# Modulation tiles of the first block's mixers on GpSimd, and the forget gate's two terms in one product

**Trace summary.** How to read it: one execution, slowest core, us unless ns; L and a number is a source line. 1 busy time by engine, 2 the same in 40 slices (tenths; PEclk the granted TensorE clock), 3 DMA queues, 4 the chain that set the end, 5 groups by cost and what they waited for, 6 DMA issues and landing times.

```text
span 2293.1 us, 31930 instructions
## 1 busy us (share of the span) xinstructions
PE 2223.0 (97%) x11865; PEld 1869.8 (82%) x11865; DVE 1586.1 (69%) x1885; ACT 1097.4 (48%) x1288; POOL 61.4 (3%) x90
## 2 busy tenths in 40 slices
PE   7999989999999999999999999999999999999998
PEld 6887877887788786788788799978878888998887
DVE  6886876885776786666655778675566557867555
ACT  4434654444434465434544464654444446565443
POOL 1000110000000110000000000000000000000000
PEclk8999998999999999999999999999999999999999
DMA  8986544886687473566465564356556555435653
GB/s 308 347 306 194 192 145 167 318 315 201 219 286 257 149 225 134 190 221 212 161 206 186 165 178 133 129 188 197 183 175 197 185 186 157 130 112 175 209 184 109
DMA packets 325042, 454.56 MB, mean 198 GB/s; under 512 B 32722, under 2 KB 270040, under 8 KB 324952
## 3 DMA queue, kind: packets, MB, share of 16 engines
q1 hardware_dynamic: 320952, 440.98, 57.9%
q0 software_dynamic: 3728, 11.31, 1.7%
q10 hardware_dynamic: 272, 1.05, 0.1%
HBM read 449.91 MB, written 1.05 MB: 197 GB/s over the span
## 4 chain that ended last, share of the span: by engine, by line
PE 86%; DVE 6%; ACT 4%; issue 2%; DMA 1%; SPq 1%; DVEq 0%; ACTq 0%
PE ps L612 20%; PE ps L614 20%; PE ps L613 20%; PE ps L605 5%; PE ps L606 4%; PE ps L607 4%; PE ps L775 2%; DVE wlo L1941 1%; PE ps L757 1%; ACT whi L1315 1%; PE ps L758 1%; PE ps L760 1%; PE ps L924 1%; PE ps L702 1%; PE ps L1032 1%
## 5 line engine op out<-in xcount | busy, mean ns | idle before, releaser
L1941 DVE TENSOR_TENSOR wlo<-raw,whi 128x2048 fp32r<-128x2048 f32 (+1 forms) x348 | 791.8, 2278 | 355.9 <-ACT whi L1315 354.6
L1315 ACT ACTIVATE whi<-raw 128x2048 fp32r<-128x2048 f32 x346 | 660.3, 1911 | 302.4 <-PE ps L614 242.5
L612 PE MATMUL ps<-whi,xl 128*128 128x512 f32 x1472 | 592.6, 403 | 0.0
L614 PE MATMUL ps<-whi,xh 128*128 128x512 f32 x1472 | 575.0, 391 | 0.0
L613 PE MATMUL ps<-wlo,xh 128*128 128x512 f32 x1472 | 574.8, 391 | 0.0
L612 PEld LDWEIGHTS ps<-whi,xl 128*128 128x128 f32 x1472 | 277.4, 188 | 61.8 <-issue 4.7
L614 PEld LDWEIGHTS ps<-whi,xh 128*128 128x128 f32 x1472 | 277.0, 188 | 60.0
L613 PEld LDWEIGHTS ps<-wlo,xh 128*128 128x128 f32 x1472 | 277.4, 188 | 58.6 <-issue 4.3
L605 PE MATMUL ps<-xl,whi 128*128 128x256 f32 x864 | 251.6, 291 | 1.6 <-DVE wlo L1941 1.6
L612 PE MATMUL ps<-whi,hidl 128*128 128x512 f32 x640 | 252.1, 394 | 0.4 <-DVE hidl L2133 0.4
L614 PE MATMUL ps<-whi,hidh 128*128 128x512 f32 x640 | 249.2, 389 | 0.0
(11 more groups left out here) (399 smaller groups left out, 2381.6 us busy)
## 6 DMA issues: line engine op xcount, KB each, us to landing
raw<-in_ffn_w_in_dram SPq DMA_DIRECT2D x176, 512.0 KB
arena<-in_ada_w_dram SPq DMA_DIRECT2D x144, 512.0 KB, 6.3
raw<-in_w_in_dram SPq DMA_DIRECT2D x54, 1024.0 KB
raw<-in_ffn_w_out_dram SPq DMA_DIRECT2D x44, 1024.0 KB
raw<-in_w_ffn_gate_dram SPq DMA_DIRECT2D x88, 512.0 KB
raw<-in_w_ffn_up_dram SPq DMA_DIRECT2D x88, 512.0 KB
raw<-in_w_ffn_down_dram SPq DMA_DIRECT2D x44, 1024.0 KB
raw<-in_w_out_dram SPq DMA_DIRECT2D x16, 1024.0 KB
```

Of the source, the lines that this page charges most:

```text
L612: pe.matmul(o, al, wh, start=start, stop=False, **kw)
L614: return pe.matmul(o, ah, wh, start=False, stop=stop, **kw)
L1315: act.activation(whi[:, k % 3, :], raw[:, k % 3, :], ACT.Copy).then_inc(hi_done, 1)
L1941: tt(a[0], a[1], a[2].bitcast(F32), ALU.subtract).then_inc(lo_done, 1)
```

**Timings so far.**

- measured time, median of 3: 2298.12 us
- profiled execution, its own time: 2294.87 us
- span of the profile: 2293.1 us
- TensorE busy: 2223.0 us, 97%
- VectorE busy: 1586.1 us, 69%
- ScalarE busy: 1097.4 us, 48%
- GpSimd busy: 61.4 us
- VectorE, modulation tiles (L2103), x104: 139.4 us
- issue to landing of an `ada_w` tile, median: 6.3 us

**Computes.**

```python
mod = cond @ ada_w[l] + ada_b[l]
sh1, sc1, g1, sh2, sc2, g2, sh3, sc3, g3 = jnp.split(mod, N_MOD, axis=-1)
...
hn = _modulate(_rms_norm(h, norm_g[l, 1]), sh2, sc2)
z = hn @ w_in[l]
...
log_f = jax.nn.log_sigmoid((z[..., FOX_F0:IN_COLS] + fox_fb[l]).astype(jnp.float32))
o_d = _forgetting_attention(qd, kd, vd, log_f)
...
# _forgetting_attention: cum is the running sum of log_f over the tokens
s = jnp.einsum('bqhd,bkhd->bhqk', qi, k).astype(jnp.float32) * scale
s = s + jnp.transpose(ci, (0, 2, 1))[..., None] - cum_k[:, :, None, :]
```

**Change tried.** The 16 tiles of a mixer are loaded by GpSimd's own queue and summed there in two passes (`add_tile`): a multiplication by the scalar, in place, and an addition to the sum. Eight tiles come before the spread copies and eight behind them. VectorE's tiles and the sync engine's loads in these mixers go; those in the FFNs stay. The forget gate's two terms become one product of 36 rows for each head and query block: rows 0 to 3 hold the running sum on the left and the selector on the right, rows 32 to 35 hold ones on the left and the negated running sum, for each head its own row, on the right, and the rows between are zero. GpSimd clears and sets the left side in each mixer; the right side is set once and its last four rows are written in each mixer. Declarations of semaphores and of GATEROWS = 36 are left out below.

```diff
@@ -32,6 +32,7 @@
 ADAM = (0, 0, 24, 40, 64, 88, 104)
+SP_TILES = {1: 0, 3: 24, 4: 48}
 
@@ -161,8 +162,8 @@
         S0 = c1(4, 384)
-        gcum = c1(2, S)
-        sel = c1(4, P)
+        cum_right = c1(4, S)
+        cum_left = nrm[:, 2, :]
         c1.at = ARENA - 1024
@@ -508,16 +512,6 @@
 
-                    def tiles(i):
-
-                        first = {3: 0, 4: 2, 6: 4, 8: 6, 9: 8, 10: 10, 11: 12, 12: 14}
-                        for q in range(first[i], first[i] + 2) if i in first else ():
-                            sp.wait_ge(adam_used, ADAM[m] + q + 1)
-                            sp.sem_inc(sp_waited, 1)
-                            at = 3072 * (m % 3) + 1024 * (q % 2)
-                            sp.dma_start(adam[:, q % 2, :], ada_chunks[(m // 3) * KC + q // 2, :, at:at + 1024]
-                                         ).then_inc(adam_loaded[q % 2], 16)
-
                     if L.b == 0:
@@ -526,10 +520,8 @@
                                 load(L, k, whole(as8, k, cols8(w_in, l, col)))
-                            tiles(i)
                         for g in range(4):
                             load(L, k0 + 11 + g, whole(as2, k0 + 11 + g, rows2(w_out, l, ORDER[g], 4)))
-                            tiles(11 + g)
                     else:
@@ -930,10 +922,8 @@
                             o, keys = out_of[qb](h), P * (qb + 1)
-                            pe.matmul(o, gcum[0:4, 0, qb * P:qb * P + P], sel[0:4, h, 0:1].to_broadcast([4, keys]), start=False,
-                                      stop=True, skip_group_check=True)
-                            last = pe.matmul(o, sel[0:4, h, 0:P], gcum[0:4, 1, 0:keys], start=False, stop=True,
-                                             skip_group_check=True)
+                            last = pe.matmul(o, cum_left[0:GATEROWS, qb * P:qb * P + P], cum_right[0:GATEROWS, h, 0:keys],
+                                             start=False, stop=True, skip_group_check=True)
                 last.then_inc(s["scores"], 1)
@@ -1898,8 +1888,8 @@
                 tt(lbt[:, 1, :], b1, lbt[:, 4, :], ALU.subtract).then_inc(s["lam"], 1)
-                tt(sel[0:4, :, :], ident[0:4, 0:4].unsqueeze(2).to_broadcast([4, 4, P]),
-                   ident[0:4, 0:4].unsqueeze(2).to_broadcast([4, 4, P]), ALU.mult)
+                st(dve.memset(cum_right[0:GATEROWS, :, :], 0.0))
+                dve.tensor_copy(cum_right[0:4, :, :], ident[0:4, 0:4].unsqueeze(2).to_broadcast([4, 4, S]))
 
@@ -2092,13 +2082,12 @@
 
-                parts = 2 if m in (2, 5) else 3
-                at, k = q % 2, 2 * two + q // parts
-                dve.wait_ge(adam_loaded[at], (16 * (ADAM[m] // 2 + q // 2 + 1)) + 48 * two)
+                at, k = q % 2, 2 * two + q // 3
+                dve.wait_ge(adam_loaded[at], (16 * (SP_TILES[m] // 2 + q // 2 + 1)) + 48 * two)
                 if q == 0:
...
                 dve.wait_ge(adam_used, ADAM[m] + 6 * two + (q + 2))
-                seg = acc[:, 1024 * (q % parts):1024 * (q % parts) + 1024]
+                seg = acc[:, 1024 * (q % 3):1024 * (q % 3) + 1024]
                 scalar = condT[:, 0, bass.ds(k, 1)]
@@ -2460,10 +2449,6 @@
 
-                def tiles(first, last):
-                    for q in range(first, last):
-                        ada(m, q)
-
                 def gelu_in(nth, z, tmp):
@@ -2478,9 +2463,7 @@
                 lo(L, k0 + 2)
-                tiles(0, 2)
                 lo(L, k0 + 3)
-                tiles(2, 4)
                 lo(L, k0 + 4)
@@ -2515,15 +2498,16 @@
 
-                tiles(4, 6)
                 lo(L, k0 + 7)
...
                 st(stt(f, f, 0.0, w, ALU.min, ALU.subtract))
-                dve.tensor_tensor_scan(gcum[0:4, 0, 0:P], ones_row[0:4, :], f[:, 0:P], 0.0, ALU.mult, ALU.add)
+                dve.wait_ge(gate_rows, l + 1)
+                dve.tensor_tensor_scan(cum_left[0:4, 0:P], ones_row[0:4, :], f[:, 0:P], 0.0, ALU.mult, ALU.add)
                 st(dve.drain())
-                st(dve.tensor_tensor_scan(gcum[0:4, 0, P:S], ones_row[0:4, :], f[:, P:S], gcum[0:4, 0, P - 1:P],
+                st(dve.tensor_tensor_scan(cum_left[0:4, P:S], ones_row[0:4, :], f[:, P:S], cum_left[0:4, P - 1:P],
                                           ALU.mult, ALU.add))
-                ts(gcum[0:4, 1, :], gcum[0:4, 0, :], -1.0, None, ALU.mult).then_inc(s["foxcum"], 1)
+                stt(cum_right[32:36, :, :], cum_left[0:4, :].unsqueeze(1).to_broadcast([4, 4, S]), -1.0,
+                    ident[0:4, 0:4].unsqueeze(2).to_broadcast([4, 4, S]), ALU.mult, ALU.mult).then_inc(s["foxcum"], 1)
 
@@ -2533,7 +2517,6 @@
                 lo(L, k0 + 8)
-                tiles(6, 8)
 
@@ -2543,14 +2526,12 @@
                 logits(L, st, 0, S0, amask, 32 ** -0.5)
-                tiles(8, 10)
                 lo(L, k0 + 10)
...
                 logits(L, st, 1, S1, amask, 32 ** -0.5)
-                tiles(10, 12)
                 lo(L, k0 + 11)
@@ -2563,7 +2544,6 @@
                 gelu_in(2, zt["gu"], gu_tmp)
-                tiles(12, 13)
                 dve.wait_ge(s["gu_e"], 2 * l + 2)
@@ -2575,10 +2555,8 @@
                     ALU.mult).then_inc(s["dout"], 1)
-                tiles(13, 14)
                 rest_out(L, 2, 0, 2, s0f[:, 1024:1536])
                 logits(L, st, 2, S1, amask, 1.0)
-                tiles(14, 16)
                 sums_of(L, st, 2)
@@ -2660,12 +2638,42 @@
                 pool.wait_ge(h_ready, 4 * n)
+                if l:
+                    pool.wait_ge(s["cy"], 2 * l)
+                else:
+                    pool.wait_ge(s["lam"], 1)
+                st(pool.memset(cum_left[0:GATEROWS, :], 0.0))
+                st(pool.memset(cum_left[32:36, :], 1.0))
+                pool.sem_inc(gate_rows, 1)
                 for half, o in enumerate(tap_weights(n + 1)):
...
                 ins.then_inc(taps_ready, 1)
+
+            def modulation_tiles(n, first, last):
+
+                m = n + 1
+                for q in range(first, last):
+                    until(adam_used, ADAM[m] + q + 1)
+                    at = 3072 * (m % 3) + 1024 * (q % 2)
+                    pool.dma_start(adam[:, q % 2, :], ada_w[m // 3, P * (q // 2):P * (q // 2) + P, at:at + 1024]
+                                   ).then_inc(tile_loaded[q % 2], 16)
+                    if q > first:
+                        add_tile(m, q - 1)
+                add_tile(m, last - 1)
+
+            def add_tile(m, q):
+
+                pool.wait_ge(tile_loaded[q % 2], 16 * ((m // 3) * KC + q // 2 + 1))
+                if q == 0:
+                    pool.wait_ge(acc_init, 16 * m)
+                pool.wait_ge(adam_used, ADAM[m] + q + 2)
+                seg = acc[:, 1024 * (q % 2):1024 * (q % 2) + 1024]
+                st(pool.tensor_scalar(adam[:, q % 2, :], adam[:, q % 2, :], condT[:, 0, q // 2:q // 2 + 1], 0.0, ALU.mult,
+                                      ALU.add))
+                pool.tensor_tensor(seg, adam[:, q % 2, :], seg, ALU.add).then_inc(adam_used, 1)
 
@@ -2701,7 +2709,9 @@
                     tap_operands(n, n // 3)
+                    modulation_tiles(n, 0, 8)
                     spread_rows(n // 3)
+                    modulation_tiles(n, 8, 2 * KC)
                 if n == 5:
...
 
```

More of the change, by code:

```diff
@@ L215, in program @@
         adam_used = sem("adam_used")
+        tile_loaded = [sem(f"tile_loaded{i}") for i in range(2)]
         acc_zeroed, acc_init, accg_init = sem("acc_zeroed"), sem("acc_init"), sem("accg_init")
@@ L235, in program @@
         tail_turned, tail_hidh, tail_hid = sem("tail_turned"), sem("tail_hidh"), sem("tail_hid")
+        gate_rows = sem("gate_rows")
         tap_select, taps_ready, conv_spread = sem("tap_select"), sem("taps_ready"), sem("conv_spread")
@@ L325, in tap_weights @@
                     for t in (gate[:, m % 2, :], acc[:, 2048:3072])]
+        GATEROWS = 36
         tap_eye = prm[:, 32:64]
```

**Predicted.** The prediction took the chain through VectorE and weight loads as the bound: up to 9 us gained per mixer, outweighed by GpSimd's pace and hold-ups, net +3 us per mixer, twice, giving 2304 us, range 2281 to 2326.

**After the run.** The edit cost 1.6% of the run time.

The changed kernel took 2334.72 us in the median (2330.86 to 2336.12, 4 runs) beside 2296.70 us (2295.10 to 2299.72) for the kernel before: a ratio of 1.0161, interval 1.0146 to 1.0176, so 38 us slower. The profiled execution has a span of 2329.1 us.

What follows compares the result with a forecast made beforehand.

Steps and rivals of the forecast that it cites:

- GpSimd and VectorE hold each other up: In the mixers: two VectorE tiles took 5.79 us instead of 2.68 beside GpSimd's product; VectorE's conversions wait for GpSimd's passes too.
- A tile takes GpSimd 5.4 to 6.2 us: GpSimd's modulation tiles: two passes, set beside a 2.88 us product, and a load's issue of about 0.54 us.
- The spread copies would start late because GpSimd's eight tiles end late: First mixer: eight tiles from 252.4 end at 302 to 309 us; the spread copies had started at 301.83.
- The sums of the last eight tiles end at 360 to 373, and give the gain back: First mixer's end: the modulation product is wanted at about 355 us, so most of 9 us or more is lost.
- Half of the gate's products, 4.1 us per mixer: Forget gate on TensorE: halving its 32 small products takes about 4.1 us per mixer off the chain.
- The tiles off VectorE give about 5 us per mixer, and the sync queue is freed: Mixer chain: 16 tiles of about 1.3 us leave VectorE, four on the chain; sync stops waiting for tile buffers.
- The faster case: GpSimd scaling about 1.3 us, tile about 5: sums end in time, 8 us per mixer gained; faster by over 0.2%: 0.36.

**Why the prediction was wrong.**

The main cause: GpSimd's two passes over each tile read SBUF, and VectorE's operations with two inputs in SBUF wait until such a pass is over. With memsets of about the same length in their place, which write and do not read (the sums are left out), and all waits, loads and products as changed, the kernel took 2298.5 us, as long as before (ratio 1.0002), instead of 2334.7 us. The passes' reads and the waits that come of them thus cost 36 us, and 25 of them come from the first eight tiles of the two mixers alone, ahead of the second attention scores, which the spread copies wait for.

- *Slower was forecast, at 2304 us, with a range up to 2326.* The direction was right; the loss was 38 us instead of 6, outside the range.
- *GpSimd and VectorE hold each other up.* Read rightly from two tiles that took 5.79 us beside GpSimd's tap products. But it was used to price GpSimd's tiles, and for VectorE it came in as a remainder: "conversions on the vector engine wait for GpSimd's passes too", in a net of 3 us per mixer. That is the term that was mis-sized, and it was put on the wrong operations. Against 32 tiles of about 1.3 us that left VectorE, 41 us, about 65 us of busy time came back to it over both mixers, nearly all in waits inside the records. The conversions bore only 2.9 us of it (794.7 us in all, before 791.8); the rest fell on the other, mostly shorter operations: a product of 128 x 2 took 2.23 us instead of 0.16, a scan of 4 x 128 took 2.52 instead of 0.41. An operation that meets a reading pass can wait to its end, however short it is itself, and these operations lie on the chain that led to the second scores. VectorE was busy 1610.1 us with the passes, 1556.4 with memsets and 1544.1 with neither. The Trainium skill, page "SBUF — State Buffer", section "Who interferes with whom", says that an instruction with two SBUF inputs contends with a GpSimd instruction that reads SBUF and not with one that only writes, and that the one behind waits in full. The runs agree: a conversion of 128 x 2048 took 2.29 us beside memsets and 4.27 beside the addition, an operation on 128 x 2 took 0.16 us beside a memset and a product of that size 2.23 beside the addition.
- *A tile takes GpSimd 5.4 to 6.2 us.* The sum itself does not come out: two passes of 2.88 us and an issue of 0.54 make 6.3 us. Measured were 5.65 us per tile for the first eight (258.55 to 303.75 us) and 5.16 for the last eight (336.11 to 377.38). That the first lies in the stated range is partly luck: it is made up of a scaling pass of 1.68 us and an addition of 2.63 in the mean, an issue of 0.6 and an idle 0.6 us ahead of the issue, which the forecast did not have.
- *The spread copies would start late because GpSimd's eight tiles end late.* The eight tiles did end about where it was said (303.75 us, said 302 to 309), but the copies waited for TensorE's second scores until 320.41, as the VectorE chain ahead of these was late. With memsets they started 13.6 us earlier behind the start of the mixer. The step had the right engine but the wrong wait.
- *The sums of the last eight tiles end at 360 to 373, and give the gain back.* They ended at 377.4, of which 2.9 us is a later start of the mixer. That mechanism was right: without any pass the kernel took 2283.7 us, with memsets 2298.5, so GpSimd's pace, with what memsets hold up, is worth 15 us, and that is as much as the change gains without any pass (2298.4 to 2283.7). How the 15 us divide between the two is open.
- *Half of the gate's products, 4.1 us per mixer.* On the spot it was 5.4 us (8.3 to 2.9), as the granted clock in most of the old products was 0.52 and in the new ones 1.00. To the end less of it came through: the product alone made the kernel 7 us faster for both mixers (2291.0 beside 2298.4). In its profile a wait of TensorE for ScalarE ahead of these products is 6.9 us longer over both mixers; part of the gain can have gone there, which no run shows.
- *The tiles off VectorE give about 5 us per mixer, and the sync queue is freed.* This came out smaller: from the kernel with the product alone (2291.0 us) to the changed kernel with no pass at all (2283.7) it is 7 us for both mixers, loads on GpSimd included. The gain of the whole change, with the sums left out, was thus 15 us and not twice 9.
- *The faster case: a scaling pass of about 1.3 us gives 2282 us.* Its condition held when nothing was in the way (1.12 us), and yet the kernel was slower: the mean was 1.68 us beside VectorE's work, and VectorE's waits were not in that sum. 2283.7 us came only with the passes gone.

**What to carry to other kernels.**

Before elementwise work goes to GpSimd, count what VectorE's chain does in the same stretch: each VectorE operation with two SBUF inputs, however short, can wait out most of a GpSimd pass that reads SBUF (2.23 us instead of 0.16), so the price goes by the number of such meetings, and not by the work moved. It matters most where VectorE sets the pace: the passes' reads cost about 25 us ahead of the second scores and about 5 us behind them. Memsets of the same length in place of the passes tell most of the hold-up from the pace in one run; what memsets themselves hold up stays in it.

**What the runs showed of the hardware.**

- GpSimd memsets did not hold up operations with two SBUF inputs (a conversion kept 2.29 us), but they did hold up VectorE's operations of one tensor and scalars: 128 x 2 took 1.86 us beside memsets, and 4 x 256 took 1.20 us beside them and 2.47 beside the passes, against 0.15 and 0.33 us before. The Trainium skill, page "SBUF — State Buffer", section "Who interferes with whom", says that this form can enter a mode that uses the shared ports.
- 32 products of 4 rows ran at a granted clock of 1.00 and then 0.52, though the records show TensorE busy throughout; 16 products of 36 rows in the same place ran at 1.00.
- GpSimd's passes over 128 x 1024 float32, by their shortest records: a multiplication by a scalar per partition 1.12 us, an addition of two tiles 2.34 us, a memset 0.95 us. Between the addition of a tile and the next issue lay another 0.6 us.
